# Block sums of the compressed cache: four sequences early in 32-row strips, and the kept window copied in the recurrence

## The chip, the cores and the metric

The kernel runs on one core of a Trainium2 chip, in one launch. The metric is the device time of one execution in microseconds; smaller is better. The core has five instruction streams: PE (TensorE, matrix products; "PEld" is its loading of weights), DVE (VectorE), ACT (ScalarE), POOL (GpSimd) and SP (SyncE, which here only reads numbers into registers and issues DMAs). The streams run side by side and wait for each other by semaphores. TensorE's clock has two levels, 1.2 and 2.4 GHz; "PEclk" in a view is the granted share of the upper one.

## The reference, cut to what matters

One layer of a decoder runs for a prompt of 256 tokens and for 8 sample sequences of 8 tokens each, which have a cache of 2048 earlier tokens in 16 pages of 128. The part that the change touches is the compressed branch of the attention of the samples, and the stored window cache:

```python
def compress(kv_blocks, w_cmp):
    return jnp.einsum('bnlcgd,cld->bncgd', kv_blocks, w_cmp)
...
past_c = pool_cmp[layer, page_table].reshape(DB, nbp, BLOCK, 2, N_KV, HEAD_DIM)
summ = compress(past_c, w_cmp)          # 32 block sums a sequence: keys and values
...
s_c = einsum('bqghd,bngd->bqghn', qg, kc) * scale      # scores against the 32 sums
p_c = masked_softmax(s_c, vis)
o_c = einsum('bqghn,bngd->bqghd', p_c, vc)
top = top_k(sum of p_c over heads)      # the blocks that the selected branch reads
...
kw = jnp.concatenate([win_buf, kv_win], axis=1)        # 512 kept rows, 8 new ones
return y, kw[:, T:]                                    # rows 8 to 519 are stored
```

So each of a sequence's 16 pages is multiplied by a weight for each row of a block and feature, and the 64 rows of each block are summed. That needs the cache and the weight w_cmp only, not the queries.

## The kernel before, in words

Weights come as granules: 128 rows of four feature tiles by 256 (or 128) columns. ScalarE rounds a granule to a high part, VectorE (or GpSimd) subtracts to get the remainder, and TensorE makes three products of high and low parts (`three_passes`, line 340). Raw, high and low granules have four slots each, and every stream walks through its own list of work in the order in which the code writes it.

The stages that matter, in order of time:

- `project_qkv` (line 487) projects to queries, keys, values and gates in 44 granules (`parts.load`, line 222). At granule 12 SP also issues eight copies of 504 kept window rows from the old cache to the output, DRAM to DRAM (line 530). GpSimd stores x and the low part of the normed x, then idles.
- `prompt_setup` (line 673) transposes queries and keys. SP loads w_cmp and the page table here.
- `prompt_attention` (line 795) runs over four heads of each group; in each head over 8 units of scores, softmax and products. Between the units TensorE runs 16 granules of a merge gate's projection (`granules`, line 873), 64 in all, in slots of four. SP loads granule n once granule n-4 is used (line 850). ScalarE rounds them (`round_early`, line 959) at fixed places in its list: granule 4 of a head stands ahead of the first exponentials, granule 5 ahead of the second pair (lines 997 to 1003). GpSimd makes the remainders (line 866). At granule 3 of the first head SP also loads the first eight pages to be summed.
- `sample_attention` (line 1087) runs over the 8 sequences. `turn` (line 1214) transposes four groups of selected pages and the window, scores them and the 32 block sums, and after the softmax makes the products. `block_sums(b)` (line 1206) sums the pages of one sequence: GpSimd weighs four pages (line 1197) into each of four signals m0 to m3, and TensorE multiplies each page with a 0/1 matrix, `blocksum`, so that page 4n+j adds to rows of strip j (32 rows) of bank 0. The four strips of one sequence are added up afterwards by the constant `fold` (line 1239). The first sequence's sums are made ahead of turn 0; those of sequence b+1 in the midst of turn b. SP reads page numbers from the table into registers (`page_numbers`, line 779: one TENSOR_LOAD and two register moves a number) and issues one DMA a page: `load_summed`, `load_selected` and `load_window`.
- The recurrence (SP's list from line 1742) runs over 8 pairs of heads, with 8 granules of the other half of the gate in each pair, in four slots.

Of the kernel before, what the change touches and what calls it, by code (L numbers as in the profile page):

```python
# [19 lines left out]
ds = bass.ds  # L20
# [229 lines left out]
def _layer(nc, a, o, top):  # L250
# [234 lines left out]
    gates = w(3, 48)  # L485

    def project_qkv():
        v = Carve(work, w.at)
# [3 lines left out]
        byfeat = v(4, NT)  # L492
        held, turned = sem("qkv_held"), sem("qkv_turned")
# [10 lines left out]
        with nc.Block() as block:  # L504
            @block.sync
            def _(sp):
# [18 lines left out]
                for g in range(4, 4 * NCH):  # L525
                    c, n = g // 4, width(g // 4)
                    parts.load(sp, 0, g, wv[:, g % 4 * 4:g % 4 * 4 + 4, c * 256:c * 256 + n], n)
                    if g == 12:
                        for b in range(DB):
                            sp.dma_start(o["kv_win_sample"][0, b, 0:WIN - TS].rearrange("t c g d -> t (c g d)"),  # L530
                                         a["cache_kv_win"][0, b, TS:WIN].rearrange("t c g d -> t (c g d)")).then_inc(win_stores, 16)
# [3 lines left out]
                sp.wait_ge(win_stores, 16 * DB)  # L535
# [78 lines left out]
            def _(pool):  # L614
# [5 lines left out]
                pool.wait_ge(low_out, 32)  # L620

# [41 lines left out]
    wcmp = w(2, HD)  # L663
    qrows = w(DB, 2, P)
    kT = w(2, 2, NT)
    qT = w(2, HPG, T)
    table = w(NPG * DB)
# [5 lines left out]
    def prompt_setup():  # L673
# [5 lines left out]
        kc_in, table_in, gd_out, gd_in = sem("ps_wcmp"), sem("ps_table"), sem("ps_gd_out"), sem("ps_gd_in")  # L679
        zeroed, q_t, q_got, multiplied, sum_made, sum_got, kct, kcgot = (  # L680
            sem(f"ps_{n}") for n in ("zeroed", "q_t", "q_got", "mult", "sum_made", "sum_got", "kct", "kcgot"))
        with nc.Block() as block:
            @block.sync
            def _(sp):
                for half in range(2):
                    sp.dma_start(wcmp[64 * half:64 * half + 64], a["w_cmp"][0].rearrange("c l d -> l c d")).then_inc(kc_in, 16)
                sp.dma_start(table[0:1, :].bitcast(I32), a["page_table"].rearrange("b n -> (b n)").unsqueeze(0)).then_inc(table_in, 16)
                sp.wait_ge(table_in, 16)

# [63 lines left out]
            def _(dve):  # L753
                dve.wait_ge(kc_in, 32)
# [14 lines left out]
    xT_rows = xT[:, :, :].rearrange("p a t -> p (a t)")  # L769
# [3 lines left out]
    sel_slot = pages[0:4] + [pages[5], more[0], page_rows(qT_rows)]  # L773
    slot = dict(w=pages[4], c0=page_rows(xT_rows[:, 0:2048]), c1=page_rows(xT_rows[:, 2048:4096]), c2=more[1], c3=more[2])
    landed = {n: top.enter_context(nc.semaphore(f"sa_landed_{n}")) for n in slot}
    sel_landed = [top.enter_context(nc.semaphore(f"sa_landed_s{i}")) for i in range(7)]
    cmp_, sel_ = (a[n][0].rearrange("n t c g d -> n t (c g d)") for n in ("cache_kv_cmp", "cache_kv_sel"))

    def page_numbers(first, n):
        numbers = table[0:1, first:first + n].bitcast(I32)  # L780
        return nc.values_load_multi_w_load_instructions(numbers, engines=[mybir.EngineType.SP], min_val=0, max_val=a["cache_kv_cmp"].shape[1] - 1)[1]

    def load_summed(sp, q, four):
        for j in range(4):
            sp.dma_start(slot[f"c{q}"][:, j:j + 1, :], cmp_[ds(four[j], 1), :, :].rearrange("n t c -> t n c")).then_inc(landed[f"c{q}"], 16)
# [9 lines left out]
    def prompt_attention():  # L795
# [13 lines left out]
        TILES = 16  # L809
        nLp = overlay("n_lo_prompt", "ring", 6016, [P, KD, NT])  # L810
# [13 lines left out]
        PE = Steps(sem("pa_pe"), ["cmp", "s0", "s1", "ctrans"] + [x for u in U for x in [f"t{u}"] + [f"s{u + 2}"] * (u < 6) + [f"o{u - 1}"] * (u > 0)] + ["o7"])  # L824
        DV = Steps(sem("pa_dve"), ["gates", "csub", "cp", "soft0", "soft1"] + [x for u in U for x in [f"soft{u + 2}"] * (u < 6) + [f"o{u - 1}"] * (u > 0)] + ["o7"])
# [7 lines left out]
        with nc.Block() as block:  # L833
            @block.sync
            def _(sp):
                def first_pages():
                    numbers = page_numbers(0, 8)
                    for q in range(2):
                        load_summed(sp, q, numbers[4 * q:4 * q + 4])

# [4 lines left out]
                for n in range(4 * TILES):  # L845
# [5 lines left out]
                    if n == 3:  # L851
                        first_pages()
# [8 lines left out]
            def _(pool):  # L861
                for q in range(4):
                    pool.dma_start(nLp[:, 4 * q:4 * q + 4, :], low_dram[:, 4 * q:4 * q + 4, :]).then_inc(low_in, 16)
                for n in range(4 * TILES):
                    pool.wait_ge(early_rounded, n + 1)
                    nc.gpsimd.tensor_tensor(early_low[n % 4][:, :, :], early_raw[n % 4], early_high[n % 4][:, :, :].bitcast(F32), ALU.subtract).then_inc(early_cut, 1)

            @block.tensor
            def _(pe):
# [26 lines left out]
                for h in range(HPG):  # L896
                    pe.wait_ge(AC.sem, AC.at("q1", h))
                    pe.wait_ge(DV.sem, DV.before(h))
                    settled(pe)
                    for u in U:  # L900
# [12 lines left out]
                    def product(u):  # L913
                        gp, e, qi, hs, nk = unit(u)
                        pe.wait_ge(AC.sem, AC.at(f"pt{u}", h))
                        if u >= 2:
                            pe.wait_ge(DV.sem, DV.at(f"o{u - 2}", h))
# [98 lines left out]
            def _(dve):  # L1016
# [4 lines left out]
                for h in range(HPG):  # L1021
# [49 lines left out]
                    soft(1)  # L1071
                    for u in U:
# [14 lines left out]
    def sample_attention():  # L1087
# [10 lines left out]
        PT = v2(3, 512)  # L1098
        rest, top = v(NBLK), v(2, 8)
# [34 lines left out]
        LAST = DB - 1  # L1134

        with nc.Block() as block:
            @block.sync
            def _(sp):
# [3 lines left out]

                numbers, others = page_numbers(8, 8), page_numbers(0, 8)
                load_summed(sp, 2, numbers[0:4])
                load_selected(sp, 0, others[0:4])
                load_summed(sp, 3, numbers[4:8])
                load_selected(sp, 1, others[4:8])
                others = page_numbers(8, 8)
                for q in (2, 3):
                    load_selected(sp, q, others[4 * q - 8:4 * q - 4])  # L1150
                load_window(sp, 0)
                numbers = page_numbers(NPG, 12)
# [1976 lines left out]
```

## Time and profile before

| | us |
|---|---|
| median of 3 runs | 2671.99 |
| lowest and highest run | 2652.42 and 2681.24 |
| profiled execution | 2671.77 |
| its span, first to last instruction | 2669.9 |

| engine | busy us | share of the span |
|---|---|---|
| PE | 2388.3 | 89% |
| DVE | 1300.0 | 49% |
| ACT | 977.4 | 37% |
| POOL | 417.2 | 16% |

The share is an average over stages that have different limits, so the stages are read one by one. A row of the timeline gives start, duration, engine, line, operation, the count that was merged, and in brackets the idle time of that engine ahead of it with what ended it. A DMA row of SP is the issue, not the transfer. A matmul of full 32-bit data shows as two rows.

### The profile page before, as it was taken

How to read it: one execution, taken by the hardware profiler on the slowest of the kernel's cores; microseconds unless marked ns; L12 is line 12 of the kernel's file. 1: busy time of each engine (PE TensorE's matmuls, PEld its weight loads, DVE VectorE, ACT ScalarE, POOL GpSimd, SP SyncE). 2: the span in 40 equal slices, each digit the busy share in tenths (PEclk: the TensorE clock that was granted, in tenths of full speed). 3: DMA queues.
4: the chain of work that ended last, by engine and by line, in shares of the span. 5: the costliest groups of instructions: out<-in, count | busy, mean ns of one | idle time of the engine just before them, and what ended most of it. 6: DMA issues, size and time to landing. Idle time of an engine off the chain costs nothing. (4 is left out here: it accounts for less than half of the span.)

```text
span 2669.9 us, 58405 instructions
## 1 busy us (share of the span) xinstructions
PE 2388.3 (89%) x22904; PEld 2160.4 (81%) x22904; DVE 1300.0 (49%) x2419; ACT 977.4 (37%) x1902; POOL 417.2 (16%) x528
## 2 busy tenths in 40 slices
PE   6897999578859998888879899899998999999898
PEld 3895888344439986777769899799998999999898
DVE  4562333123325545565655443766664335666532
ACT  2333444234433343333334332444443223444332
POOL 0001333466610002223220000000000000000000
PEclk9997999778879998999998999999999999999999
DMA  4843433668855522223227462444444444444453
GB/s 151 294 137 108 106 91 89 227 234 294 290 168 164 151 74 50 64 58 74 62 64 263 122 179 71 150 145 149 150 146 125 150 149 135 151 146 147 129 159 102
DMA packets 370463, 381.73 MB, mean 143 GB/s; under 512 B 37690, under 2 KB 329613, under 8 KB 368985
## 3 DMA queue, kind: packets, MB, share of 16 engines
q1 hardware_dynamic: 363956, 358.80, 44.5%
q0 software_dynamic: 1872, 15.73, 1.6%
q10 hardware_dynamic: 4438, 4.40, 0.6%
q8 instruction: 146, 2.39, 0.4%
q14 instruction: 51, 0.42, 0.0%
HBM read 359.17 MB, written 27.94 MB: 145 GB/s over the span
## 5 line engine op out<-in xcount | busy, mean ns | idle before, releaser
L232 DVE TENSOR_TENSOR ffn_lo<-ffn_raw,ffn_hi 128x1024 fp32r<-128x1024 f32 x264 | 319.5, 1223 | 367.2 <-ACT ffn_hi L228 366.9
L228 ACT CAST ffn_hi<-ffn_raw 128x1024 fp32r<-128x1024 f32 x264 | 275.6, 1048 | 558.5 <-PE banks L344 526.0
L344 PE MATMUL banks<-n_hi,ffn_hi 128*128 128x320 f32 x1408 | 437.5, 311 | 15.6 <-DVE ffn_lo L232 15.6
L344 PE MATMUL banks<-n_lo_ffn,ffn_hi 128*128 128x320 f32 x1408 | 436.5, 310 | 0.0
L344 PE MATMUL banks<-n_hi,ffn_lo 128*128 128x320 f32 x1408 | 436.4, 310 | 0.0
L344 PEld LDWEIGHTS banks<-n_hi,ffn_hi 128*128 128x128 f32 x1408 | 265.6, 189 | 17.0 <-issue 16.8
L344 PEld LDWEIGHTS banks<-n_hi,ffn_lo 128*128 128x128 f32 x1408 | 265.6, 189 | 0.0
L344 PEld LDWEIGHTS banks<-n_lo_ffn,ffn_hi 128*128 128x128 f32 x1408 | 265.6, 189 | 0.0
L344 PE MATMUL banks<-g_hi,ffn_hi 128*128 128x320 f32 x704 | 220.4, 313 | 13.5 <-DVE ffn_lo L232 13.5
L344 PE MATMUL banks<-g_lo,ffn_hi 128*128 128x320 f32 x704 | 219.5, 312 | 0.0
L344 PE MATMUL banks<-g_hi,ffn_lo 128*128 128x320 f32 x704 | 219.3, 312 | 0.0
L2897 POOL COPY ffn_work<-ffn_work 128x2 f32<-128x2 f32 x88 | 23.2, 264 | 781.4 <-ACT ffn_work L2868 543.5
L344 PEld LDWEIGHTS banks<-g_hi,ffn_hi 128*128 128x128 f32 x704 | 133.9, 190 | 14.0 <-issue 14.0
L344 PE MATMUL banks<-n_hi,shift_hi 128*128 128x320 f32 x400 | 124.4, 311 | 13.9 <-DVE shift_lo L232 13.9
L232 DVE TENSOR_TENSOR merge_lo<-merge_raw,merge_hi 128x1024 fp32r<-128x1024 f32 x64 | 78.2, 1224 | 119.1 <-ACT merge_hi L228 117.6
L344 PEld LDWEIGHTS banks<-g_lo,ffn_hi 128*128 128x128 f32 x704 | 134.0, 190 | 0.0
L344 PEld LDWEIGHTS banks<-g_hi,ffn_lo 128*128 128x128 f32 x704 | 133.9, 190 | 0.0
L344 PE MATMUL banks<-n_hi,qkv_hi 128*128 128x320 f32 (+1 forms) x336 | 107.2, 319 | 20.5 <-DVE qkv_lo L232 20.5
L344 PE MATMUL banks<-n_lo_shift,shift_hi 128*128 128x320 f32 x400 | 124.3, 311 | 0.0
L344 PE MATMUL banks<-n_hi,shift_lo 128*128 128x320 f32 x400 | 124.2, 310 | 0.0
L228 ACT CAST merge_hi<-merge_raw 128x1024 fp32r<-128x1024 f32 x64 | 66.8, 1047 | 140.2 <-PE banks L344 122.1
L2257 POOL TENSOR_TENSOR gate_low<-work,gate_high 128x512 fp32r<-128x512 f32 x64 | 83.3, 1311 | 214.9 <-ACT gate_high L2168 214.9
(471 smaller groups left out, 5411.9 us busy)
## 6 DMA issues: line engine op xcount, KB each, us to landing
ffn_raw<-w_up SPq DMA_DIRECT2D x176, 512.0 KB, 3.7
ffn_raw<-w_down SPq DMA_DIRECT2D x88, 512.0 KB, 3.6
ring_attention<-cache_kv_sel SPq DMA_DIRECT2D x96, 256.0 KB, 4.6
shift_raw<-w_in SPq DMA_DIRECT2D x48, 512.0 KB, 3.7
qkv_raw<-w_in SPq DMA_DIRECT2D x40, 512.0 KB, 4.7
ring_attention<-w_in SPq DMA_DIRECT2D x64, 256.0 KB, 2.9
xT<-cache_kv_cmp SPq DMA_DIRECT2D x64, 256.0 KB, 4.6
work<-cache_kv_cmp SPq DMA_DIRECT2D x64, 256.0 KB, 5.4
```

Of the source, the lines that this page charges most:

```text
L228: self.nc.scalar.copy(self.hi[:, j % 4, :, 0:n], self.raw[:, j % 4, :, 0:n]).then_inc(self.rounded, 1)
L232: self.nc.vector.tensor_tensor(self.lo[:, j % 4, :, 0:n], self.raw[:, j % 4, :, 0:n], self.hi[:, j % 4, :, 0:n].bitcast(F32), ALU.subtract ...
L344: ins = nc.tensor.matmul(out, lhs, rhs, start=first and n == 0, stop=last and n == 2)
L2257: nc.gpsimd.tensor_tensor(gate_low[n % 4][:, :, :], gate_raw[n % 4], gate_high[n % 4][:, :, :].bitcast(F32), ALU.subtract).then_inc(gate_c ...
L2897: nc.gpsimd.tensor_copy(dst[:, 0:2], ub[:, u, T:T + 2])
```

## The change

Where the sums are made: the pages of sequences 0 to 3 (EARLY = 4) are now weighed and summed ahead of the sample attention. One load group is no longer four pages of one sequence but page number pg of four sequences, and sequence s of the four goes to strip s of the sums. 16 matmuls (pages pg = 4h to 4h+3, four sequences) are run in each head h of the prompt attention for each half of the 512 columns, into columns 192 to 447 of banks 6 and 7, and VectorE adds them to `summed_early`. SP loads the strips of the first head in `project_qkv` and those of head h+1 in head h; GpSimd weighs the first 16 pages in `project_qkv`, and the others between its remainders, by the table WEIGHED.

Sequences 4 to 7 (LATE = 4) follow the same scheme in turns 0 to 3 of the sample attention: four pages of each of four sequences a turn, added to `vsum` by VectorE. Turns 4 to 7 sum nothing. No sums stand ahead of turn 0, and `take_sums` of ScalarE is gone. Products with the sums use the 32 rows of a sequence's strip.

The window copies move from granule 12 of `project_qkv` to the recurrence, one for each pair of heads after granule load 6. w_cmp and the page table are loaded in `project_qkv`. The last head of the prompt attention loads the selected pages 0 and 1 of sequence 0.

```diff
+    def strip_numbers(first, turn):
+        return [page_numbers((first + s) * NPG + 4 * turn, 4) for s in range(4)]
+    def load_strips(sp, place, signal, numbers, i):
+        for s in range(4):
+            sp.dma_start(place[:, s:s + 1, :], cmp_pages[ds(numbers[s][i], 1), :, :].rearrange("n t c -> t n c")).then_inc(signal, 16)
+    def weigh(place, s):
+        x = place[:, s, :].rearrange("p (c g d) -> p c g d", c=2, d=HD)
+        return nc.gpsimd.tensor_tensor(x, x, wcmp.unsqueeze(2).to_broadcast([P, 2, NKV, HD]), ALU.mult)
...
 (project_qkv, SP)
-                    if g == 12:
-                        for b in range(DB):
-                            sp.dma_start(o["kv_win_sample"][0, b, 0:WIN - TS]..., a["cache_kv_win"][0, b, TS:WIN]...).then_inc(win_stores, 16)
+                    if g == 18:
+                        sp.wait_ge(table_in, 16)
+                        numbers = strip_numbers(0, 0)
+                        sp.wait_ge(low_out, 32)
+                    if g in (18, 22, 26, 30):
+                        load_strips(sp, early_slot[(g - 18) // 4], early_pages[(g - 18) // 4], numbers, (g - 18) // 4)
...
 (prompt_attention, SP: after the load of granule n)
-                    if n == 3:
-                        first_pages()
+                    h, step = n // 16, n % 16 - 4
+                    if h < EARLY - 1:
+                        if step == 0:
+                            numbers = strip_numbers(0, h + 1)
+                        if step in (0, 2, 4, 6):
+                            load_strips(sp, early_slot[step // 2], early_pages[step // 2], numbers, step // 2)
+                    else:
+                        if step == 0:
+                            numbers = page_numbers(0, 8)
+                        if step in (0, 2):
+                            load_selected(sp, step // 2, numbers[2 * step:2 * step + 4])
...
 (prompt_attention, GpSimd: after the remainder of granule n)
+        WEIGHED = (0, 1, 3, 4, 6, 7, 9, 10, 12, 14, 16)
+                    h, step = n // 16, n % 16 - 6
+                    if h < EARLY - 1 and step >= 0:
+                        for k in range(WEIGHED[step], WEIGHED[step + 1]):
+                            if k % 4 == 0:
+                                pool.wait_ge(early_pages[k // 4], 64 * (h + 2))
+                            last = weigh(early_slot[k // 4], k % 4)
...
 (prompt_attention, TensorE: at the start of head h)
+                    pe.wait_ge(early_weighted, 4 * h + 4)
+                    for half in range(2):
+                        cols = slice(256 * half, 256 * half + 256)
+                        for i in range(4):
+                            pg = 4 * h + i
+                            for s in range(4):
+                                last = mm(bank[6 + half][32 * s:32 * s + 32, 192:448], const("blocksum")[:, 30 - 2 * pg:62 - 2 * pg], early_slot[i][:, s, cols], start=i == 0, stop=i == 3)
+                    PE.done("sums", last)
...
 (sample_attention, SP)
+                numbers = page_numbers(8, 8)
+                for q in (2, 3):
+                    load_selected(sp, q, numbers[4 * q - 8:4 * q - 4])
                 load_window(sp, 0)
+                new_rows(0)
+                numbers = strip_numbers(EARLY, 0)
+                for n in Q:
+                    load_strips(sp, slot[f"c{n}"], landed[f"c{n}"], numbers, n)
                 numbers = page_numbers(NPG, 12)
                 for i in (4, 5, 6):
                     load_selected(sp, i, numbers[4 * i - 16:4 * i - 12])
                 for b in range(LAST):
                     fourth = page_numbers((b + 1) * NPG + 12, 4)
+                    if b + 1 < LATE:
+                        numbers = strip_numbers(EARLY, b + 1)
                     sp.wait_ge(PE.sem, PE.at("pv0", b))
                     load_selected(sp, 4 * b + 7, fourth)
+                    if b + 1 < LATE:
+                        sp.wait_ge(summed, b + 1)
+                        for n in Q:
+                            load_strips(sp, slot[f"c{n}"], landed[f"c{n}"], numbers, n)
+                    if b + 2 < DB:
+                        numbers = page_numbers((b + 2) * NPG, 12)
                     sp.wait_ge(PE.sem, PE.at("pvw", b))
                     load_window(sp, b + 1)
                     new_rows(b + 1)
+                    if b + 2 < DB:
                         for q in range(3):
                             load_selected(sp, 4 * b + 8 + q, numbers[4 * q:4 * q + 4])
...
 (recurrence, SP: turn p over pairs of heads)
                     for n in range(8):
                         gate_load(p, n)
+                        if n == 6:
+                            keep_window(p)
```

Three places show how the streams are ordered. The first is SP in the prompt attention, from the early raw granules on (ring_attention<-w_in; L850 before, L872 now); TENSOR_LOAD and ISA are the reading of page numbers. Before:

```order
L850 DMA ring_attention<-w_in 128x4x128 x4
L781 TENSOR_LOAD work
L781 ISA x16
L785 ISA
L785 DMA xT<-cache_kv_cmp 128x512
```

Now, in the first head and in the same way in the second and third:

```order
L872 DMA ring_attention<-w_in 128x4x128 [waits eg_used]
L503 TENSOR_LOAD work
L503 ISA x8
L503 TENSOR_LOAD work
L503 ISA x8
L503 TENSOR_LOAD work
L503 ISA x8
L503 TENSOR_LOAD work
L503 ISA x8
L510 ISA
L510 DMA xT<-cache_kv_cmp 128x512
```

One read of eight numbers behind the first four granules became four reads of four numbers behind the fifth, in three heads.

The second is TensorE at the start of a head; L902 and L949 are the scores against the prompt's own block sums, L893 and L932 the first scores. Before:

```order
L868 UNCONDITIONAL_BRANCH [waits barrier_Pool_Activation_PE_DVE_SP_release]
L902 MATMUL banks<-work,ring_attention 128x4 [waits pa_act,pa_dve]
L902 MATMUL banks<-work,ring_attention 128x4 x7
L893 MATMUL banks<-work,ring_attention 128x128 x2
L893 MATMUL banks<-work,ring_attention 128x256 x2
```

Now:

```order
L945 MATMUL banks<-xT,cst 32x256 [waits ep_weighted,pa_act,pa_dve]
L945 MATMUL banks<-xT,cst 32x256 x7
L945 MATMUL banks<-work,cst 32x256 x4
L945 MATMUL banks<-oT,cst 32x256 x4
L945 MATMUL banks<-xT,cst 32x256 x8
L945 MATMUL banks<-work,cst 32x256 x4
L945 MATMUL banks<-oT,cst 32x256 x4
L949 MATMUL banks<-work,ring_attention 128x4 x8
```

32 matmuls of 256 columns stand ahead of the head's own work, behind a further wait for GpSimd's weighing.

The third is TensorE in turn 0 of the sample attention; L1211 and L1256 are the block sums, L1219 and L1264 the transposes of selected pages. Before, at its start:

```order
L1211 MATMUL banks<-work,cst 32x512 [waits sa_pool]
L1211 MATMUL banks<-work,cst 32x512 x3
L1219 MATMUL banks<-cst,ring_attention 128x128 [waits sa_landed_s0]
L1219 MATMUL banks<-cst,ring_attention 128x128 x7
L1239 MATMUL banks<-cst,work 128x32 [waits sa_sums_got]
```

Now, after the turn's scores:

```order
L1277 MATMUL banks<-work 128x8 x2
L1256 MATMUL banks<-ring_attention,cst 32x512 [waits sa_pool,sa_dve]
L1256 MATMUL banks<-ring_attention,cst 32x512 x3
L1256 MATMUL banks<-ring_attention,cst 32x512 [waits sa_pool]
L1256 MATMUL banks<-ring_attention,cst 32x512 x3
L1256 MATMUL banks<-work,cst 32x512 [waits sa_pool]
```

The transposes no longer stand behind sums at the start of the stage; the first sums that this stage makes come in turn 0 after its last scores, where before those of sequence 1 came.

## Rows read from the trace of the kernel before

**Rows 1.** The page's first line.
```profile
span 2669.9 us, 58405 instructions
```
**Rows 2.** Four stages: length, busy PE, PEld, DVE, ACT, POOL (xinstructions), PEclk, DMA, GB/s.
```profile
53.00:233.00 180.00, 160.69 (x1071) 158.43 (x1071) 100.29 (x146) 65.16 (x107) 0.54 (x1) 0.95 0.60 192
253.00:480.00 227.00, 214.77 (x1360) 191.30 (x1360) 81.51 (x264) 95.48 (x267) 83.32 (x68) 0.92 0.41 107
480.00:781.00 301.00, 216.53 (x2738) 120.20 (x2736) 94.42 (x240) 109.56 (x236) 158.16 (x128) 0.83 0.71 246
987.00:1410.00 423.00, 365.56 (x8254) 296.89 (x8254) 244.51 (x487) 151.81 (x306) 102.53 (x84) 0.93 0.27 70
```
**Rows 3.** Timeline of the projection: the window copies, and what waits afterwards.
```profile
84.98 5.05 SPq L530 DMA_DIRECT2D out_kv_win_sample<-cache_kv_win  x8
...
114.61 1.04 ACT L228 CAST qkv_hi<-qkv_raw 128x1024 fp32r<-128x1024 f32 x1 [20.35 <-DMA qkv_raw<-w_in]
...
116.97 0.63 PE L344 MATMUL banks<-n_hi,qkv_hi 128*128 128x320 f32 x1 [9.58 <-DVE qkv_lo L232]
```
**Rows 4.** Stretches of it, TensorE alone: length, busy (xinstructions), PEclk, DMA, GB/s.
```profile
105.00:110.00 5.00, 2.39 (x17) 1.00 1.17 374
110.00:115.00 5.00, 0.00 (x0) 0.71 0.64 205
...
120.00:130.00 10.00, 10.00 (x63) 0.88 0.46 132
```
**Rows 5.** Timeline of SP: prompt attention's start, and two turns of the sample attention.
```profile
252.80 2.07 SPq L850 DMA_DIRECT2D ring_attention<-w_in  x4
257.95 5.33 SPq L785 DMA_DIRECT2D xT<-cache_kv_cmp  x8
...
569.40 6.05 SPq L789 DMA_DIRECT2D ring_attention<-cache_kv_sel  x12
...
591.86 4.24 SPq L785 DMA_DIRECT2D work<-cache_kv_cmp  x8
600.31 4.61 SPq L789 DMA_DIRECT2D work<-cache_kv_sel  x8
```
**Rows 6.** Timeline of the prompt attention: loads 4 and 5, then head 1's granule 5.
```profile
268.13 2.66 SPq L850 DMA_DIRECT2D ring_attention<-w_in  x2
...
325.00 0.37 SPq L850 DMA_DIRECT2D ring_attention<-w_in  x1
...
328.67 0.62 ACT L965 CAST early_high<-ring_attention 128x512 fp32r<-128x512 f32 x1 [0.43 <-DMA ring_attention<-w_in]
...
329.70 0.49 ACT L990 ACTIVATE ring_attention<-ring_attention 128x256 f32<-128x256 f32 x1
...
332.01 0.60 PE L935 MATMUL banks<-cst,ring_attention 128*128 128x128 f32 x4
```
**Rows 7.** Timeline of turn 1 in the sample attention: half its sums, its last transpose.
```profile
576.54 1.90 PE L1211 MATMUL banks<-work,cst 128*32 128x512 f32 x16
...
587.11 0.27 PE L1324 MATMUL banks<-cst,work 128*64 128x128 f32 x1 [1.21 <-DVE work L1436]
```
**Rows 8.** Timeline of the sample attention: first weighing and sums, ends of turns 6 and 7.
```profile
484.97 9.81 POOL L1197 TENSOR_TENSOR xT<-xT,work 128x512 f32<-128x512 f32 x8 [10.25 <-issue]
494.74 9.83 POOL L1197 TENSOR_TENSOR work<-work 128x512 f32<-128x512 f32 x8
...
504.62 1.94 PE L1211 MATMUL banks<-work,cst 128*32 128x512 f32 x8 [2.96 <-POOL work L1197]
...
751.32 0.27 PE L1324 MATMUL banks<-cst,work 128*64 128x128 f32 x1 [1.21 <-DVE work L1436]
...
779.91 0.27 PE L1324 MATMUL banks<-cst,work 128*64 128x128 f32 x1 [1.21 <-DVE work L1436]
```
**Rows 9.** Timeline of turn 0: the next sequence's page loads, and their weighing.
```profile
520.92 4.36 SPq L785 DMA_DIRECT2D xT<-cache_kv_cmp  x8
...
527.18 9.82 POOL L1197 TENSOR_TENSOR xT<-xT,work 128x512 f32<-128x512 f32 x8 [22.61 <-DMA xT<-cache_kv_cmp]
```
**Rows 10.** Who waited for the recurrence's gate remainders: us, times.
```profile
PE banks L344: 0.9, 3
```

More of the change, by code:

```diff
@@ L772, in _layer @@
     more = [page_rows(left(4 * KVC)) for _ in range(3)]
-    sel_slot = pages[0:4] + [pages[5], more[0], page_rows(qT_rows)]
-    slot = dict(w=pages[4], c0=page_rows(xT_rows[:, 0:2048]), c1=page_rows(xT_rows[:, 2048:4096]), c2=more[1], c3=more[2])
+    sel_slot = early_slot[0:2] + pages[2:4] + [pages[5], more[0], page_rows(qT_rows)]
+    slot = dict(w=pages[4], c0=pages[0], c1=pages[1], c2=more[1], c3=more[2])
     landed = {n: top.enter_context(nc.semaphore(f"sa_landed_{n}")) for n in slot}
     sel_landed = [top.enter_context(nc.semaphore(f"sa_landed_s{i}")) for i in range(7)]
[L777 to L785, printed above, removed]
+    sel_ = a["cache_kv_sel"][0].rearrange("n t c g d -> n t (c g d)")
+    strips = Carve(work, 17648)
+    summed_early = strips(KVC)
     def load_selected(sp, i, four):
@@ L1071, in _ @@
                     soft(1)
+                    dve.wait_ge(PE.sem, PE.at("sums", h))
+                    sums, made = summed_early.rearrange("p (a b) -> p a b", b=256), psum[:, 6:8, 192:448]
+                    DV.done("sums", tt(sums, sums, made, ALU.add) if h else nc.vector.tensor_copy(sums, made))
                     for u in U:
@@ L1134, in sample_attention, with sums_of @@
         LAST = DB - 1
+        LATE = DB - EARLY
+        def sums_of(b):
+            return (summed_early if b < EARLY else vsum), group(b % EARLY)
         with nc.Block() as block:
@@ L1178, in _ @@
                     new_rows(b + 1)
-                    if after:
-                        for q in (2, 3):
-                            load_summed(sp, q, numbers[4 * q:4 * q + 4])
-                        numbers = page_numbers((b + 2) * NPG, 12)
+                    if b + 2 < DB:
                         for q in range(3):
@@ L1254, in turn @@
                     for g in range(NKV):
-                        last = mm(bank[6][group(g), 128:192], pcT[:, group(g)], vsum[:, head_cols(g)], start=True, stop=True)
+                        last = mm(bank[6][group(g), 128:192], pcT[strip, group(g)], sums[strip, head_cols(g)], start=True, stop=True)
                     PE.done("ocmp", last)
```

142 lines of the change are left out of this document (71 added, 71 removed).

## The prediction

> **What bounds the kernel now.** The profiled execution took 2671.77 us, of which the span is 2669.9 [rows 1]; it lies 0.2 us below the median of the runs, so a difference worked out on its rows can be read against either. I read the stages first, by stretches. The change touches four of them: the projection of queries, keys and values, the prompt attention, the sample attention and the recurrence [rows 2]. In the first two and in the recurrence TensorE is busy for 161 of 180, 215 of 227 and 366 of 423 us: what is added there to TensorE, or makes it wait, counts in full. In the sample attention it is busy for only 217 of 301 us at a clock of 0.83: something else holds it up, and that is what the change attacks.
>
> Then the waits in each stage. In the projection the eight window copies are issued at 85 us; behind them a weight granule comes so late that ScalarE waits 20.35 us for it and TensorE 9.58 us [rows 3], and the clock then drops [rows 4]. In the prompt attention TensorE is packed, and the question is which granule or rounding is due next; in the sample attention TensorE stands before the block sums and waits for GpSimd, which weighs 16 pages in 19.65 us [rows 8].
>
> **The change, part by part.**
>
> *Projection: window copies out, four strips of pages in.* The wait of 9.58 us goes. So does its clock loss: after it TensorE runs at the lower level until some 122.4 us (0.88 over 120 to 130 is 2.4 us at half rate [rows 4], and 3.0 us from 116.97 to 120), half of 5.4 us, 2.7. Together -12.3. In place of 8 copies that read and write 1 MB each come 16 page loads, 4 MB read only, spread over four gaps of four granules. SP also spends four table reads and four page issues once, some 10 us, between two weight loads. A granule's load is issued four granules ahead, and slots of rounded weights are four deep too, so I cost this at nothing; without that cover it would be those 10 us once. The 16 weighings fall on GpSimd, which does next to nothing here.
>
> *Table reads.* Their price recurs, so it comes first. From the end of four raw loads, 252.80 + 2.07, to the first page, 257.95, a read of 8 numbers takes 3.08 us; from 596.10 to 600.31 one of 12 takes 4.21 [rows 5]. That is 0.28 us a number and 0.82 for the read. The new strip_numbers makes four reads of 4 numbers: 4 x 1.95 = 7.8 us. Bounds: 4.5 if only the numbers count (16 x 0.28), 12.3 if every read costs what one of 8 does. I take 7.8, the line through both rows.
> The Trainium skill (Runtime: NRT & Kernel Launch, Instruction fetch mechanics) gives about 200 ns a register even in bulk, for loads from HBM; the table here lies in SBUF. By it the four reads would take 3.2 us and a read of 8 would take 1.6, and the row with 3.08 does not agree.
>
> *Prompt attention: block sums on TensorE.* Eight matmuls of 32 output rows and 512 columns take 1.90 us [rows 7]. 32 of 256 columns are twice that in columns, 3.65 with the overlap of neighbours; four heads, +14.6. They stand at a head's start, where TensorE has no other work to give up. Bounds: 7.3 a head if they run at half clock throughout, nothing less than 3.6.
>
> *Prompt attention: SP.* This is the term that I think matters. In each of the first three heads SP does, between granule loads 4 and 5 of that head, four reads (7.8) and four page issues (half of the 4.24 that eight take, 2.1) [rows 5]. Load 5 normally follows load 4 by 2.3 us (two loads span 2.66) [rows 6]; now by 0.4 + 7.8 + 2.1 = 10.3, which is 8.0 late, and it lies behind 1 MB of pages, of which I count 0.7 us: 8.7. Who waits? ScalarE rounds granule 5 at 328.67, already waiting 0.43 for the DMA, and only afterwards computes the second pair of exponentials, ending at 330.3; TensorE needs those for its transposes at 332.01 [rows 6]. So 1.7 us are covered and TensorE stands for 7.0 us, three times: +21. In the last head SP reads 8 numbers for selected pages instead (3.1): load 5 is 4.0 late with the queue, +2.3. The strips at later steps cost issue time alone, and those loads have been waiting for TensorE; nothing. After a wait of 9.58 us the clock had dropped and cost 2.7; after 7 us I take 2.5, three times, +7.5. Bounds: 0 and 10.
> GpSimd gets 48 weighings of 1.23 us (9.82 for eight [rows 9]) beside 83 us of rounding remainders in 227 [rows 2]: 142 in all. They come after the remainder of their granule, and there are at most two at a time, 2.5 us. I cost this at nothing, covered by rounding done ahead; up to 1 us a head if it is not. VectorE's four small adds lie beside TensorE's granules.
>
> *Sample attention.* Before, TensorE waits for the first sums until 506.6 [rows 8] and starts its first sequence there. Now that sequence's sums exist and it starts at 480.4. But the strips of the later four sequences stand behind a read of 8 (3.1), 12 loads (6), two small loads (0.8) and four reads (7.8) on SP: first issue at 498.0. A group of four pages has landed 6.3 us after its first issue (520.92 to 527.18 [rows 9]): 504.3. Weighing 19.65, last sums 1.94: 525.9. The rest of the sequence takes 8.9 (578.4 to 587.4 [rows 7]): done at 534.8.
> From there SP's own work sets the pace. For each of the next three strips it issues 16 pages (8.7), reads 12 numbers (4.2), issues window and new rows (2.9) and 12 selected pages (6.05 [rows 5]), makes five reads of 4 (9.75) and issues four more pages (2.0): 33.6 us a round. The first of these strips is issued at 530.9, after the first value products; the third at 598.1. It lands at 604.4, is weighed by 624.1, summed by 625.1, and the fourth sequence ends at 634.0. Four sequences remain that sum nothing: 28.6 us each, like the last one now (751.32 to 779.91 [rows 8]), 748.4. Before it was 780.2: -31.8. With reads at 4.5 or 12.3 it is -47 or -10.
>
> *Recurrence.* One window copy a pair of heads, queued ahead of one gate load. A copy's traffic, 2 MB, is 5.5 us at the 374 GB/s seen while the copies run now [rows 4]; a gate load is issued four granules ahead, and TensorE waits 0.9 us in all for these granules [rows 10]. Nothing, with 0 to +8 as bounds.
>
> Sum: -12.3 + 14.6 + 23.3 + 7.5 - 31.8 = +1.3, so **2673 us**. What is won in two stages is given back in the third.
>
> **Rivals.** A difference of 1%, 26.7 us, is about what a measurement of this kernel can tell from none.
> 1. *The reads are cheap* or granule 5 is covered after all. At 4.5 us for four reads each microsecond saved counts three times in the prompt attention and 1 + 3 x 1.25 times in the sample attention: 3.3 x 7.75 = 26 less, 2647; with the waits and their clock loss wholly gone, 2673 - 31 = 2642. For it: SP does little else in the prompt attention. Against: the two rows of reads, and ScalarE's wait of 0.43, which says that this load has no slack. 0.20.
>    A price as low as the Trainium skill's page above gives has 0.05 of that; by it 4.6 x 7.75 would go, 2637 (an estimate).
> 2. *The reads are dear*, and TensorE stands in front of the transposes of every head: SP's queue at line 850 is the place, the price is that of a read however few its numbers, and above 2.9 us a read the kernel gets slower by over 1%. At 3.08: 4.5 x 7.75 = 35 more, 2708. For it: a read of 8 is all that the trace shows on the short side. Against: 12 cost more than 8. 0.10.
> 3. *The projection keeps its wait*, because 4 MB of pages do what the copies did: +12, 2685. Against: they are read only and spread over 12 granules. 0.04.
> 4. *The copies hold up the recurrence*: 8 x 5.5 = 44 more, 2717. Against: four granules of cover. 0.04.
>
> The forecast itself has 0.62. Faster by over 1%: 0.20. Within 1%: 0.62 + 0.04 = 0.66. Slower: 0.10 + 0.04 = 0.14. The range takes in the cheap reads and most of the way to the dear ones: 2640 to 2700.
>
> **What would show it.** In the changed profile: no TensorE wait of more than 2 us between 100 and 120 us; in three heads of the prompt attention a wait of 6 to 8 us before the second transposes, with ScalarE waiting for a granule's DMA, and a smaller one in the fourth; prompt attention near 272 us long; in the sample attention TensorE idle before the block sums of the first sequence until some 526, rounds of about 33 us up to the fourth, then 28 to 29. If heads grow by only 4 us, or the rounds fall to 29, rival 1 holds; if a wait is nearer 12, rival 2. The forecast is wrong too if the first strips' weighing starts much before 504.

## The result, and the profile after

The changed kernel took 2686.86 us (median of 17 runs, 2677.78 to 2700.5), the kernel before beside it 2672.26 (17 runs, 2652.42 to 2682.39): 1.0056 times as long, 95% interval 1.0034 to 1.0077. The forecast was 2673, with 2640 to 2700 as its range and "within 1%" as the likeliest case. So the time is in the range and the case is right, yet 14 us above the forecast, and the four stages show that it came close for partly other reasons. The profiled execution took 2691.76 us, of which the span is 2689.9.

The same four stages as [rows 2], cut where they now lie (length, busy time of PE, PEld, DVE, ACT and POOL with instructions, granted clock, DMA share, GB/s):

```profile
53.00:223.00 170.00, 158.28 (x1071) 155.86 (x1071) 113.23 (x148) 65.11 (x107) 28.54 (x19) 0.97 0.57 180
242.00:509.00 267.00, 239.40 (x1616) 206.24 (x1616) 92.97 (x267) 95.10 (x268) 142.36 (x116) 0.90 0.48 139
509.00:780.00 271.00, 204.48 (x2608) 121.06 (x2608) 90.12 (x244) 104.95 (x225) 78.64 (x64) 0.81 0.62 211
987.00:1410.00 423.00, 369.88 (x8227) 298.04 (x8224) 237.71 (x470) 146.61 (x296) 100.19 (x81) 0.92 0.29 77
```

The projection is 10 us shorter and the sample attention 30, the prompt attention 40 longer. The last row covers the same stretch of time as before, with the recurrence inside it: DMA moves 77 GB/s instead of 70, and TensorE is busy for 370 instead of 366 us.

**Projection.** TensorE alone, in the stretches of [rows 4] (length, busy, granted clock, DMA, GB/s):

```profile
105.00:110.00 5.00, 5.00 (x36) 1.00 0.18 59
110.00:115.00 5.00, 5.00 (x36) 1.00 0.91 266
...
120.00:130.00 10.00, 10.00 (x70) 1.00 0.48 171
```

Where TensorE stood for 9.58 us it is busy throughout, at the full clock, though the first pages pass in the same 10 us.

**Prompt attention.** What TensorE waited for between 223 and 509 us (total, times, longest), the two rows that matter:

```profile
PE banks L984 <- ACT ring_attention L1039: 20.2, 4, 6.2
...
PE banks L344 <- DMA n_lo_prompt<-n_lo_kept: 3.0, 1, 3.0
```

In the kernel before, the second of them, the wait for the stored remainders at the first head, was longer:

```profile
PE banks L344 <- DMA n_lo_prompt<-n_lo_kept: 7.6, 1, 7.6
```

The first is the wait before the second transposes that the prediction named. The timeline of the second head shows how it comes about, as [rows 6] do for before:

```profile
312.77 9.65 SPq L872 DMA_DIRECT2D ring_attention<-w_in  x2
327.96 2.27 SPq L510 DMA_DIRECT2D xT<-cache_kv_cmp  x4
330.28 0.99 SPq L872 DMA_DIRECT2D ring_attention<-w_in  x2
...
335.12 0.62 ACT L1014 CAST early_high<-ring_attention 128x512 fp32r<-128x512 f32 x1 [8.07 <-DMA ring_attention<-w_in]
335.64 0.50 ACT L1039 ACTIVATE ring_attention<-ring_attention 128x256 f32<-128x256 f32 x1
...
336.79 1.11 PE L984 MATMUL banks<-cst,ring_attention 128*128 128x128 f32 x4 [5.81 <-ACT ring_attention L1039]
```

SP has issued load 4 by 322.4 and reads the table until 327.96; load 5 follows the pages at 330.28; ScalarE has stood 8.07 us for it, and TensorE 5.81 for the exponentials behind it. What comes then is the clock (TensorE alone):

```profile
332.00:333.00 1.00, 0.00 (x0) 1.00 0.73 215
333.00:334.00 1.00, 0.00 (x0) 0.75 0.87 251
334.00:335.00 1.00, 0.00 (x0) 0.50 1.23 312
...
342.00:343.00 1.00, 1.00 (x6) 0.50 0.82 301
343.00:344.00 1.00, 1.00 (x5) 0.63 0.09 33
344.00:345.00 1.00, 1.00 (x8) 1.00 0.41 56
```

The granted clock falls to the lower of its levels (1.2 instead of 2.4 GHz) during the wait and stays there for some 7 us of full work. The four waits have these stretches around them:

```profile
270.00:280.00 10.00, 6.95 (x25) 0.66 0.89 292
331.00:345.00 14.00, 8.21 (x30) 0.63 0.89 278
395.00:419.00 24.00, 18.66 (x67) 0.57 0.70 219
463.00:475.00 12.00, 9.17 (x38) 0.72 0.64 192
```

Row by row of 1 us, TensorE was busy at the lower level for 5.8, 6.9, 18.3 and 6.6 us in them. Half of that is lost, by the prediction's way of counting: 18.8 us, where it had 7.5.

**Sample attention.** SP's last small loads and first strip, then GpSimd's weighing of the four strips (last column: idle before, and what ended it); they answer to [rows 8, 9]:

```profile
519.98 0.35 SPq L1198 DMA_DIRECT2D ring_attention<-out_kv_win_sample  x1
526.14 5.26 SPq L510 DMA_DIRECT2D ring_attention<-cache_kv_cmp  x8
...
533.08 9.82 POOL L514 TENSOR_TENSOR ring_attention<-ring_attention,work 128x512 f32<-128x512 f32 x8 [29.69 <-DMA ring_attention<-cache_kv_cmp]
...
567.59 9.85 POOL L514 TENSOR_TENSOR ring_attention<-ring_attention,work 128x512 f32<-128x512 f32 x8 [14.92 <-DMA ring_attention<-cache_kv_cmp]
...
601.05 9.86 POOL L514 TENSOR_TENSOR ring_attention<-ring_attention,work 128x512 f32<-128x512 f32 x8 [13.78 <-DMA ring_attention<-cache_kv_cmp]
...
633.22 9.87 POOL L514 TENSOR_TENSOR ring_attention<-ring_attention,work 128x512 f32<-128x512 f32 x8 [12.47 <-DMA ring_attention<-cache_kv_cmp]
```

GpSimd waits for pages each time, in rounds of 34.5, 33.5 and 32.2 us.

**Recurrence.** TensorE from its first to its last matmul in the kernel before, then in the changed one (length, busy, granted clock, DMA, GB/s):

```profile
986.90:1388.40 401.50, 356.79 (x8219) 0.95 0.25 61
```

```profile
986.50:1408.80 422.30, 369.19 (x8221) 0.92 0.29 78
```

It is 20.8 us longer, of which the busy time grew by 12.4 with the same instructions. The wait on the gate remainders [rows 10] is still 0.9 us in three times, and no wait names the copies. The experiments take this up first.

### The profile page after: what moved, and what is told of

Read it like the earlier page. It is cut to its first block and busy times, and to the rows that moved or that the text cites. A ratio compares the mean times of both kernels' runs of the same rounds, so it can differ in the third digit from the quotient of the medians.

```text
span 2689.9 us, 58712 instructions
## 1 busy us (share of the span) xinstructions
PE 2409.2 (90%) x23032; PEld 2180.4 (81%) x23032; DVE 1322.4 (49%) x2427; ACT 973.6 (36%) x1894; POOL 423.3 (16%) x528
## 5 line engine op out<-in xcount | busy, mean ns | idle before, releaser
L344 PEld LDWEIGHTS banks<-n_hi,ffn_hi 128*128 128x128 f32 x1408 | 265.6, 189 | 17.2 <-issue 16.9
```

Source lines behind the costliest of these rows:

```text
L344: ins = nc.tensor.matmul(out, lhs, rhs, start=first and n == 0, stop=last and n == 2)
```

## Experiments

Lengths of stages below are from one profile each, unless it is said that they are means; experiment 9 shows how far such a length repeats. Beside each time stands its ratio to the kernel before, run on the same chip, with its 95% interval.

**1. Copies back in the projection.** In the changed kernel:

```diff
                     if g == 12:
+                        for b in range(DB):
+                            sp.dma_start(o["kv_win_sample"][0, b, 0:WIN - TS].rearrange("t c g d -> t (c g d)"),
+                                         a["cache_kv_win"][0, b, TS:WIN].rearrange("t c g d -> t (c g d)")).then_inc(win_stores, 16)
...
-                        if n == 6:
-                            keep_window(p)
```

> The changed kernel with the eight window copies back in the projection, behind weight granule 12, and none in the recurrence; all else as changed. Theory A: the copies in the recurrence cost what was not forecast there (the stage from 987 to 1389 us became one from 987 to 1409). Then the recurrence falls back by 15 to 20 us to some 402, the projection gets its wait of 9.6 us and 2.7 us of clock back, and the time is 2679 to 2685 against 2687. Rival B: the recurrence got longer for another reason (its granted clock falls by chance, or the instructions lie otherwise), and the copies cost it nothing. Then its length stays near 420 and the time is 2697 to 2700.

2700.63 us, 1.0092 (1.0071 to 1.0113): 10 us above the changed kernel by the ratios, 14 by the medians. The recurrence is 10 us shorter (412.2), but the projection 17 longer (240.8 instead of 223.4). What TensorE waited for there from 60 us on:

```profile
PE banks L344 <- DVE qkv_lo L232: 15.2, 4, 10.0
```

The copies' wait is back, 10.0 us, with 5.2 in three others, where the changed kernel has 2.4 in all. So the projection's term is real, and of the recurrence's 20.8 us half stays without copies in it. Neither theory comes out: the recurrence is near neither 402 nor 420 us, and the time just misses rival B's 2697 to 2700.

**2. No copies at all.** The changed kernel without keep_window and its wait; 504 of the 512 rows of each sequence's stored window are left out.

> The changed kernel without any window copy; this leaves out 504 of the 512 stored window rows of each sequence. Theory A (the copies in the recurrence cost 15 to 20 us): 2667 to 2672, the recurrence near 402 us long. Rival B (they cost nothing): 2687, within 3 us of the changed kernel, the recurrence near 420.

2682.29 us, 1.0026 (1.0004 to 1.0048): 5 us less than with them by the medians, 8 by the ratios. The recurrence is 407.2 long, between theory A's 402 and rival B's 420, and the time lies between theirs too: the copies are not shown to account for all of it.

**3. Only the copies moved.** The kernel before, with its copies taken out of the projection and put into the recurrence as in the change; nothing else.

> The kernel before with one part of the change alone: the window copies leave the projection and go to the recurrence, one for each pair of heads. Theory A: projection -12, recurrence +15 to +20, so 2675 to 2680, nothing won. Rival B (the copies cost the recurrence nothing): 2660, and TensorE has no wait near 117 us.

2665.88 us, 0.9973 (0.9956 to 0.9990). The projection is 12.8 us shorter and the recurrence 14 longer (415.5); by the medians 7.6 us are won all the same, between theory A's 2675 and rival B's 2660. What makes up for the recurrence in this profile is the prompt attention, 6.3 us shorter (238.4 instead of 244.7), with 32.2 instead of 41.5 us of TensorE's busy time at the lower level. So these times do not say what the copies cost where they went.

**4. Table read one granule earlier.** In the changed kernel the strips' numbers are read behind the load of granule 3 of a head instead of granule 4:

```diff
+                    if step == -1:
+                        numbers = strip_numbers(0, h + 1) if h < EARLY - 1 else page_numbers(0, 8)
                     if h < EARLY - 1:
-                        if step == 0:
-                            numbers = strip_numbers(0, h + 1)
...
-                        if step == 0:
-                            numbers = page_numbers(0, 8)
```

> The changed kernel with SP's reads of page numbers in the prompt attention one granule earlier: behind the load of granule 3 of a head, ahead of its wait for granule 0, in place of behind the load of granule 4. Issues, transfers and sums stay. Theory C (as forecast): the reads delay the load of granule 5, ScalarE waits for it, and TensorE waits for ScalarE before the second transposes of each head, 20.2 us in all in the profile, with some clock lost after it. SP waits at the new place anyway while TensorE makes the head's sums and scores. Then those waits fall below 4 us in all and the time is 20 to 27 us less, 2660 to 2667. Rival D: the load is late because the pages' 1 MB stands ahead of it in the DMA queues, not because of the reads. Then the waits stay at 15 us or more and the time within 7 us of 2687.

2646.52 us, 0.9904 (0.9884 to 0.9923): 40 us less than the changed kernel, twice what the waits add up to and more than theory C's 20 to 27; rival D, under which the waits would have stayed, is out. The waits themselves went, as its row shows (it answers to the first of the changed kernel's):

```profile
PE banks L982 <- ACT ring_attention L1037: 1.6, 2, 1.5
```

and the clock did not fall in the same part of the second and the third head:

```profile
300.00:326.00 26.00, 23.27 (x202) 1.00 0.57 166
360.00:390.00 30.00, 28.74 (x236) 1.00 0.67 204
```

The prompt attention with the setup ahead of it is 35.8 us shorter (249.4 instead of 285.2). Busy time at the lower level falls from 61.9 to 24.3 us in it; half the difference, 18.8, is the clock, and 18.6 went with the waits; together 37.4, near the 35.8.

**5. One read for a strip.** Experiment 4 with a second copy of the page table, stored in the order of the strips:

```diff
-        return [page_numbers((first + s) * NPG + 4 * turn, 4) for s in range(4)]
+        all16 = page_numbers(first * NPG + 16 * turn, 16, 1)
+        return [all16[4 * s:4 * s + 4] for s in range(4)]
```

> The version with the reads one granule earlier (2646.5 us), with one more change: a second copy of the page table lies in the order of the strips, so that the 16 numbers of a strip come by one read instead of four of 4. By the price of the prediction (0.82 us a read and 0.28 a number) a strip's numbers cost 5.3 us instead of 7.8; the prompt attention has cover for either, and the sample attention reads four strips on its path: 4 x 2.5 = 10 us less, 2636. Rival: only the numbers count (4.5 us either way), 2646. Other rival: a read costs 3.1 however many numbers it has, 9 us less for each of the four, 2610. In the trace: SP's time between the last issue before a strip's read and the first after it is 5.3, 4.5 or 3.1 us.

2655.77 us, 0.9932 (0.9915 to 0.9950): no gain, and above all three of the expected times. The sample attention is 278.6 us long, and was 272.7 in experiment 4, a difference that the changed kernel's own profiles show too (experiment 9). In experiment 4 SP already waits in that stage for TensorE's value products, 19.8 us in four times, so cheaper reads had little to win there.

**6. The same in the changed kernel**, where the read is on the path:

> The changed kernel (2686.9 us) with the reads where they were, but one read of 16 numbers for a strip instead of four of 4. By 0.82 and 0.28 us a granule comes 2.5 us less late in three heads of the prompt attention: waits before the second transposes of 3.7 instead of 6.2 us, -7.5, and -10 in the sample attention: 2669 if the clock falls at the shorter waits as before (62 us of busy time at the lower level in the prompt attention), 2661 if it falls in proportion to the waits (some 47 us of busy time at the lower level). Rival, only the numbers count: 2687, with waits of 6.2.

2692.97 us, 1.0074 (1.0053 to 1.0096), and waits of up to 5.6 us that add up to 19.3 instead of 20.2. SP's rows at the start of its sample attention:

```profile
518.03 0.28 SPq L1203 DMA_DIRECT2D ring_attention<-out_kv_win_sample  x1
523.81 4.02 SPq L511 DMA_DIRECT2D ring_attention<-cache_kv_cmp  x8
```

From 518.31 to 523.81 one read of 16 numbers takes 5.50 us; in the changed kernel four reads of 4 took from 520.33 to 526.14, 5.81. The price is by the number, about 0.35 us, and nearly nothing for a further read. The prediction's line through 3.08 and 4.21 gave 5.3 and 7.8: right for the one, 2 us too high for the other. The rival of experiment 6, that only the numbers count, comes nearest: the waits are 0.6 us shorter than its 6.2, and the time is 6 us above its 2687.

The Trainium skill (Runtime: NRT & Kernel Launch, Instruction fetch mechanics) also prices such a load by the register. Its 200 ns are for loads from HBM; the rows here show 0.34 to 0.36 us from SBUF.

**7. Copies in the down projection.** Experiment 4, but one copy is issued behind every sixth weight granule of the first half of the down projection:

```diff
+                    if not final and g in (5, 11):
+                        b = i * 2 + g // 6
+                        sp.dma_start(o["kv_win_sample"][0, ds(b, 1), 0:WIN - TS].rearrange("b t c g d -> (b t) (c g d)"),
+                                     a["cache_kv_win"][0, ds(b, 1), TS:WIN].rearrange("b t c g d -> (b t) (c g d)")).then_inc(win_stores, 16)
```

> The version with the reads one granule earlier (2646.5 us), but the eight window copies are issued in the first half of the down projection, one behind every sixth weight granule, instead of in the recurrence. Theory A (the copies cost the recurrence 4 to 5 us, as the runs without them say, and the rest of its lengthening is the clock's own spread): 2642, the recurrence 405 to 415 long. Theory B (all of the recurrence's lengthening, 419 against 402 us, comes from the copies): 2629, the recurrence 402. Theory C (the copies cost nothing there): 2646. If the down projection has no cover for them, up to 8 x 5.5 = 44 us more instead.

2644.59 us, 0.9885 (0.9857 to 0.9913), beside 0.9904 with them in the recurrence. The time decides nothing: it lies between theory A's 2642 and theory C's 2646, and the two intervals overlap. The recurrence, 410.1 long, is theory A's. The stages behind the recurrence last 1280.4 us as before: there the copies are hidden.

**8. All of it, and the first strip earlier.** The reads for the sample attention's first loads are made in the last head of the prompt attention.

```diff
+                        if step == 6:
+                            second_four = page_numbers(8, 8)
+                        if step == 9:
+                            first_strip = strip_numbers(EARLY, 0)
```

> All at once: reads one granule earlier, one read of 16 numbers for a strip, copies in the down projection, and the reads for the sample attention's first eight selected pages and first strip made in the last head of the prompt attention, so that the sample attention issues its first strip 11 us earlier. Theory: 2646.5 - 10 (reads) - 11 (first sums) - 4 (copies) = 2621. Rival: the first sums don't set the pace, because the later rounds wait for something else than SP (value products, exponentials): 2633 or more.

2642.1 us, 0.9870 (0.9846 to 0.9893), the lowest median, but the expected 2621 is missed, and the time is the rival's (2633 or more). GpSimd's first and last weighing of strips:

```profile
488.05 9.85 POOL L515 TENSOR_TENSOR ring_attention<-ring_attention,work 128x512 f32<-128x512 f32 x8 [21.95 <-DMA ring_attention<-cache_kv_cmp]
...
592.00 9.87 POOL L515 TENSOR_TENSOR ring_attention<-ring_attention,work 128x512 f32<-128x512 f32 x8 [17.15 <-DMA ring_attention<-cache_kv_cmp]
```

The stage begins at 471.3, so the first weighing starts 16.8 us into it instead of 24.5. Yet the fourth starts after 120.7 instead of 124.6, and the stage is 273.0 long, no shorter than the changed kernel's 267.6 to 280.9 (experiment 9). Between 500 and 640 us SP itself waits for TensorE's value products, here and then in the changed kernel:

```profile
SPq L266 <- PE banks L1341: 16.9, 4, 5.8
```

```profile
SPq L266 <- PE banks L1331: 6.8, 3, 4.7
```

**9. The same kernels again.** Two more profiles of the kernel before and two of the changed one, with no edit, to see how far a stage's length repeats.

> The kernel before, unchanged, a second profile. The question is the length of the recurrence, 401.5 us in its first profile and 408 to 422 in eight of the nine profiles of changed kernels (407 in the other), those without window copies in it too. Theory A, the recurrence's length is the clock's own spread of about 10 us between executions, with the copies worth about 5: 402 to 412 here. Theory B, something else of the change lengthens it by 8 even without the copies: 400 to 403 here.

> The kernel before once more, for the same question: theory A 402 to 412 us for the recurrence, and not the same as in the other two profiles; theory B 400 to 403.

> The changed kernel, unchanged, a second profile. Theory A: recurrence 408 to 422 us, prompt attention with its setup 282 to 294, sample attention 270 to 280. Theory B: recurrence 418 to 424. In both the wait before the second transposes is 5.5 to 6.5 us in three heads.

> The changed kernel once more, for the same question: theory A 408 to 422 us for the recurrence, differing from the other profiles by several us; theory B 418 to 424.

Single times: 2668.65 and 2673.14 us before, 2698.4 and 2678.65 after. The recurrences of the two kernels before, the first and the second:

```profile
990.40:1385.90 395.50, 349.86 (x8219) 283.47 (x8220) 236.98 (x470) 146.28 (x294) 101.45 (x82) 0.97 0.26 62
```

```profile
987.50:1391.30 403.80, 357.05 (x8219) 288.81 (x8220) 240.21 (x470) 146.06 (x294) 101.06 (x83) 0.95 0.25 61
```

And of the two changed ones (TensorE alone):

```profile
999.80:1415.50 415.70, 364.63 (x8219) 0.93 0.30 79
```

```profile
986.60:1396.10 409.50, 362.81 (x8219) 0.93 0.31 80
```

The recurrence spreads over 395 to 404 us before and over 409 to 422 after. Theory A's intervals hold three of these four lengths, theory B's none; 395.5 lies below both. A spread of 8 to 13 us between executions is there, and so is a difference of means of 15.6. Of the kernels with the change's other parts, the six profiles with copies in the recurrence (three of the changed kernel, experiments 4 to 6) have a mean length of 416.3, and the four without (1, 2, 7, 8) 409.7. So the copies go with some 6 us, in line with the 5 to 8 of experiment 2, though less than the spread. The remaining 9, from 400.3 to 409.7, are not explained by anything that was tried. They are of the size of theory B's 8, and the longest of the three profiles before (403.8) is shorter than the shortest of those four (407.2), so spread alone is a weak account of them. Nor do the two parts simply add up: experiment 3, with the copies and none of the change's other parts, has 415.5 in its one profile, 15.2 above the mean before.

The other lengths expected of the two changed profiles came out in part. The prompt attention with its setup is 289.1 and 289.2 us long, as expected; the waits before the second transposes are 5.0, 5.7 and 5.6 us and 5.1, 5.6 and 6.2, of which the first in each lies below the 5.5 to 6.5; and the sample attention, 280.9 and 267.6 beside 271.0 in the first profile, misses its 270 to 280 on both sides. Differences of up to 13 us in that stage between single profiles thus say nothing.

What follows the waits differs as well. Around them the second of these two profiles has (TensorE alone):

```profile
268.00:290.00 22.00, 18.49 (x66) 0.53 0.68 211
337.00:348.00 11.00, 7.58 (x26) 0.53 0.93 298
401.00:413.00 12.00, 7.89 (x28) 0.57 0.85 274
466.00:484.00 18.00, 18.00 (x66) 0.53 0.36 107
```

Row by row of 1 us, TensorE is busy at the lower level for 18.0, 7.1, 7.3 and 17.0 us here, and for 18.0, 7.0, 18.1 and 6.5 in the other profile. Over the three, seven of the twelve stretches lie at 5.8 to 7.3 us and five at 17.0 to 18.3; half of their sum is 18.8, 24.8 and 24.7 us.

## Why the prediction came out as it did

Means of three profiles of either kernel, against the prediction's terms:

```
stage                        before    after   change   forecast
projection                    234.9    223.2    -11.7      -12.3
prompt attention with setup   244.5    287.8    +43.4      +45.4
sample attention              302.0    273.2    -28.8      -31.8
recurrence                    400.3    415.8    +15.6        0
span                         2669.3   2687.7    +18.3       +1.3
```

**Projection.** Right, and shown from both sides: the copies alone give 12.8 (experiment 3), and putting them back brings the wait back (experiment 1). The strips' reads there had cover, as assumed: from 60 us on TensorE waits for weights only 2.4 us in all.

**Sums on TensorE.** 14.6 was right at the full clock, where a head's 32 matmuls run from 314.0 to 317.66, 3.66 us. In the first head they run from 242.49 to 248.93, most of them at the lower level, and take 6.4. In experiment 4, where the waits are gone, the prompt attention would be 14.4 us longer than before if one takes half the busy time at the lower level off both (237.3 against a mean of 222.9). This bears the term out to some 3 us only, since the wait for the stored remainders is also shorter there (2.7 us).

**SP's stall.** The mechanism was right, place, engines and order, and experiment 4 shows that it is the cause. Its waits were 6.2, 5.8 and 5.3 us for the forecast 7.0, because the four reads take 5.5 to 5.8 us and not 7.8: in the second head load 5 follows load 4 by some 8.2 us instead of 10.3. Part of this was taken back behind the pages, where the load takes 4.84 us from its issue to ScalarE's rounding and took 3.67 before: 1.2 more, where 0.7 was counted without a row for it. In the last head 2.8 for 2.3.

**Clock.** The step that said 2.5 us of loss for each of three waits is too small: 18.8 us were lost behind the four, and 24.8 and 24.7 in the two later profiles. Little of that shows in the sum of the stage, because the clock was higher elsewhere in it. In the kernel before it fell at the start of three heads:

```profile
313.00:325.00 12.00, 10.74 (x60) 0.72 0.20 49
369.00:380.00 11.00, 9.74 (x55) 0.69 0.20 48
424.00:434.00 10.00, 9.16 (x49) 0.66 0.23 53
```

With the block sums ahead of the scores it does not fall there, neither in the changed kernel's three later heads nor in experiment 4. That the sums are the whole reason is not shown: in experiment 3, without them, it fell at two of the three starts, for 3.4 us of busy time each instead of 6.8. The loss to the clock in the whole stage grew from 21.6 to 34.3 us, 12.7 (means of three, half the busy time at the lower level), where 7.5 was forecast. Without it the stage grew by 30.6 instead of 37.9, since the waits were shorter and TensorE waits 3.0 to 3.5 us for the stored remainders at the first head instead of 5.5 to 7.6 (three profiles each). That +43.4 comes so near +45.4 is luck: two misses offset each other.

**Sample attention.** First issue was forecast 17.6 us into the stage, and came after 17.5; the first weighing after 23.9, and came after 24.5; the fourth ended after 144.3 for 143.7, in rounds of 33.4 for 33.6. But "SP's own work sets the pace" is only half of it: the reads are some 2.5 us a round cheaper than in that sum, and the rounds did not shorten by it, because SP then waits for TensorE's value products, 6.8 us in three times, and 16.9 in four in experiment 8. So the agreement of the rounds is in part luck. The stage's spread is the clock's: with half the busy time at the lower level taken off, it is 233.5 to 235.0 us long in the three changed profiles, a mean of 31.5 less than before, and 2.7 went back to the clock.

**Recurrence.** "Nothing, with 0 to +8 as bounds" is the term that failed; it was +15.6, nearly all of what the sum lacked. The bounds counted traffic, and what grew is TensorE's busy time, by 11 us with the same instructions (mean 365.5 against 354.6). That is the clock: busy time at the lower level rose from a mean of 32.7 to 57.8 us, and half of the difference is 12.6. Why it fell more is open: some 6 of the 15.6 go with the copies, and 9 with nothing that was tried. That no TensorE wait names the copies was right, and did not make them free.

Of the rivals, the reads were cheap in part (5.5 to 5.8 us, between the 4.5 and the 7.8), without the gain that rival 1 joined to it; none of the others came in its size. Rival 4 named the right stage, but TensorE's wait for the gate remainders stayed near 1 us, and some 6 us go with the copies instead of 44. (Rival 2's limit of 2.9 us a read comes out as 2.8, since 25.7 us more, shared by 7.75, are 3.3 for the four reads.)

## What to carry to other kernels

Ask of a wait on a packed TensorE not only how long it is: read the granted clock behind it, row by row, since here some 20 us of waits cost another 19 to 25, and moving a table read by one granule won 40 us. Work put on TensorE where the clock used to fall may pay for part of itself: here three stretches of 6.8 us at the lower level were gone with it. Before a difference of some 15 us in one stage is explained, profile the same kernel again.

## What was not expected of the hardware

- How long the lower level lasted was not in proportion to the wait: after 6.2 us of waiting TensorE ran 5.8 us at it, after 5.3 us 18.3, after 2.8 us 6.6. In three profiles it was always near 6 or 7 us or near 18, and which of them differed from one execution to the next.
- A table read on SP is paid by the number: 5.50 us for one read of 16, 5.81 for four of 4.
- Copies from HBM to HBM behind which nothing was seen to wait went with a longer TensorE busy time in the same stage in most executions (359 to 369 us in six profiles with them, 357 to 362 in the four without).
